# Moving the second sequence's rotation table from the first slab to the second in a two-layer hybrid attention kernel

### What does this kernel compute?

```python
def rope_tables(positions, dim):
    inv_freq = ROPE_THETA ** (-jnp.arange(0, dim, 2, dtype=jnp.float32) / dim)
    ang = positions.astype(jnp.float32)[..., None] * inv_freq   # (B, S, dim/2)
    return jnp.cos(ang), jnp.sin(ang)

def apply_rope(x, cos, sin):
    half = x.shape[-1] // 2
    x1 = x[..., :half].astype(jnp.float32)
    x2 = x[..., half:].astype(jnp.float32)
    out = jnp.concatenate([x1 * cos - x2 * sin, x2 * cos + x1 * sin], axis=-1)
    return out.astype(x.dtype)

def reference(x, p, positions, norm_mix, w_in, ...):
    cos, sin = rope_tables(positions, B_ROPE)
    h = x
    for i in range(DEPTH):
        z = rmsnorm(h, norm_mix[i]) @ w_in[i]
        q_a, k_a, v_a, gate_a, c_q, c_kv, k_rope_raw, gate_b = split_cols(z, IN_SIZES)
        o_a = chunked_relpos_attention(q_a, k_a, v_a, rel_bias[i])
        o_b = mla_attention(c_q, c_kv, k_rope_raw, g_q[i], w_uq[i], g_kv[i], w_ukv[i], cos, sin)
        mixed = jnp.concatenate([o_a * jax.nn.silu(gate_a), o_b * jax.nn.silu(gate_b)], axis=-1)
        h = h + mixed @ w_out[i]
        gate = jax.nn.sigmoid(rmsnorm(h, norm_ple[i]) @ w_pg[i] + b_pg[i])
        h = h + (p[i] @ w_pe[i]) * gate
    return rmsnorm(h, norm_final)
```

### Which lines change?

The second sequence's table is no longer computed in the last 32 steps of slab 0's projections but in steps 9 to 20 of slab 1's, which are mixed with the attention of slab 0. Its angles, its sines and cosines and its negated sines lie in slots 2 to 4 of the latent keys, where before they lay in `MX`, `QB`, `KA` and `PTB`. Its positions are loaded into the same place at the end of slab 0's steps, not at the start of the kernel. The waits of slab 1's keys and queries for the table's way out are replaced by one of slab 2's rotated key. The pace model counts 0.65 us of VectorE for each of these operations.

```diff
@@ Pace.spend
-            elif kind in ("krt", "xout"):
+            elif kind in ("krt", "xout", "rope"):
                 self.on_dve(0.0, 0.65)
@@ project_steps
         if start:
             for k in range(12):
                 steps[k + 1][2].append(("rope", 0, k) if k < 11 else ("sin", 0))
-                steps[end - 32 + k][2].append(("rope", 1, k) if k < 11 else ("sin", 1))
             steps[end - 19][2].append(("bload", 0, 0))
             steps[end - 8][2].extend([("bias", 0, 0), ("bload", 0, 1)])
-            steps[end - 1][2].extend([("bias", 0, 1), ("xload", 0, 2), ("ropeout", 0), ("tables", 0, 1), ("ropeout", 1)])
+            steps[end - 1][2].extend([("bias", 0, 1), ("xload", 0, 2), ("ropeout", 0), ("tables", 0, 1), ("positions",)])
+        if (l, n) == (0, 1):
+            for k in range(12):
+                steps[k + 9][2].append(("rope", 1, k) if k < 11 else ("sin", 1))
+            steps[24][2].append(("ropeout", 1))
@@ scalar_program
                 if kind == "sin":
-                    tab = ONB[:, :] if s[1] == 0 else QB[:, 4096:6144]
+                    tab = ONB[:, :] if s[1] == 0 else CKTf[:, 3072:5120]
+                    ang = MXf[:, 1024:3072] if s[1] == 0 else tab
                     ac.wait_ge(*C.at("drope", s[1], 10))
-                    ac.act(tab.bitcast(F32), MXf[:, 1024:3072].bitcast(F32), AF.Sin).then_inc(*C.up("arope", s[1]))
+                    ac.act(tab.bitcast(F32), ang.bitcast(F32), AF.Sin).then_inc(*C.up("arope", s[1]))
...
                 elif kind == "lq" and s[3] % 2 == 0:
                     _, l, n, hh = s
-                    if (l, n) == (0, 1):
-                        for k in range(4):
-                            ac.wait_ge(*C.at(f"rope1_{k}", 2))
@@ vector_program (the same wait leaves the KA copy and the odd "lq")
             def rope_angle(i, k):
-                pos = (MXf[:, 0:1024] if i == 0 else PTB[:, 1024:2048]).bitcast(I32)
-                ang = MXf[:, 1024:3072].bitcast(F32)
-                ki, kf = PTB[:, 0:1024].bitcast(I32), PTB[:, 0:1024].bitcast(F32)
+                pos = (MXf[:, 0:1024] if i == 0 else CKTf[:, 3072:4096]).bitcast(I32)
+                ang = (MXf[:, 1024:3072] if i == 0 else CKTf[:, 3072:5120]).bitcast(F32)
+                turns = PTB[:, 0:1024] if i == 0 else CKT[:, 2, :]
+                ki, kf = turns.bitcast(I32), turns.bitcast(F32)
                 a0, a1 = ang[:, 0:512], ang[:, 512:1024]
                 if k > 0:
                     dv.wait_ge(*C.at("drope", i, k - 1))
                 if k == 0:
-                    dv.wait_ge(*(C.at("dpar") if i == 0 else C.at("arope", 0)))
+                    dv.wait_ge(*(C.at("dpar") if i == 0 else C.at("dnorm", 0, 1, 3)))
                     dv.wait_ge(*C.at(f"pos{i}", i))
...
             def rope_neg(i):
-                neg = (MXf[:, 3072:4096] if i == 0 else KA[:, 2048:3072]).bitcast(F32)
-                tab = (ONB[:, :] if i == 0 else QB[:, 4096:6144]).bitcast(F32)
+                neg = (MXf[:, 3072:4096] if i == 0 else CKT[:, 2, :]).bitcast(F32)
+                tab = (ONB[:, :] if i == 0 else CKTf[:, 3072:5120]).bitcast(F32)
...
                 elif kind == "krt":
                     _, l, n, h0 = s
+                    if (l, n) == (0, 2):
+                        for k in range(4):
+                            dv.wait_ge(*C.at(f"rope1_{k}", 2))
@@ sync_program
-                    sp.dma(PTB[:, 1024:2048].bitcast(I32),
-                           bass.AP(pos_d.tensor, pos_d[1, 0:1].offset, [[SL, 4], [0, 32], [1, SL]])).then_inc(*C.landed("pos1", 1))
...
+                elif kind == "positions":
+                    sp.wait_ge(*C.at("plat", "absorb", 0, 1))
+                    sp.dma(CKTf[:, 3072:4096].bitcast(I32),
+                           bass.AP(pos_d.tensor, pos_d[1, 0:1].offset, [[SL, 4], [0, 32], [1, SL]])).then_inc(*C.landed("pos1", 1))
                 elif kind == "ropeout":
                     i = s[1]
-                    tab = (ONB[:, :] if i == 0 else QB[:, 4096:6144]).bitcast(F32)
-                    neg = (MXf[:, 3072:4096] if i == 0 else KA[:, 2048:3072]).bitcast(F32)
+                    tab = (ONB[:, :] if i == 0 else CKTf[:, 3072:5120]).bitcast(F32)
+                    neg = (MXf[:, 3072:4096] if i == 0 else CKT[:, 2, :]).bitcast(F32)
```

More of the change, by code:

```diff
@@ L1401, in vector_program @@
                             dv.wait_ge(*C.at("gmem", "qa", l))
-                        if (l, n) == (0, 1):
-                            for k in range(4):
-                                dv.wait_ge(*C.at(f"rope1_{k}", 2))
                         dv.wait_ge(*C.at("pz", l, n, tile))
```

### Where does the old version spend its time?

The page is one execution under the profiler, slowest core; times in us unless marked ns, Lnnn a source line. Parts: engine busy times, 40 slices in busy tenths (PEclk is TensorE's granted clock), DMA queues, the critical chain, the costliest instruction groups (busy, mean ns, idle before and its releaser), DMA issues.

```text
span 2024.5 us, 36669 instructions; the slowest of 8 cores (2011.7 to 2024.5 us)
## 1 busy us (share of the span) xinstructions
PE 1911.7 (94%) x14267; PEld 1043.6 (52%) x14532; DVE 1257.4 (62%) x2725; ACT 1228.9 (61%) x2333; POOL 168.8 (8%) x416
## 2 busy tenths in 40 slices
PE   5889999998999999999989999999999999999996
PEld 2355565654556564444434455555445555555453
DVE  4666655456665544675767757564766755376868
ACT  2466585855658576766634475666546657676664
POOL 5000000000000000001120000000000000000000
PEclk9999999999999999999989999999999999999998
DMA  9422212121211193747742211111211208355523
GB/s 182 125 87 89 64 53 68 46 66 58 90 50 49 38 253 109 230 161 175 183 127 66 76 35 58 49 48 36 74 61 38 61 24 202 129 153 169 163 78 120
DMA packets 84790, 199.43 MB, mean 99 GB/s; under 512 B 9750, under 2 KB 26890, under 8 KB 82058
## 3 DMA queue, kind: packets, MB, share of 16 engines
q1 hardware_dynamic: 75050, 167.19, 25.5%
q0 software_dynamic: 9568, 29.89, 8.7%
HBM read 172.27 MB, written 52.03 MB: 111 GB/s over the span
## 4 chain that ended last, share of the span: by engine, by line
PE 81%; DVE 8%; ACT 5%; DMA 3%; issue 2%; POOL 1%; POOLq 0%; DVEq 0%; SPq 0%
PE psa L104 79%; ACT sb_pt L111 3%; DMA sb_w<-w_in 2%; PE psa L107 1%; DVE sb_pt L115 1%; DVE sb_sc L115 1%; ACT sb_sc L111 1%; DVE sb_mx L123 1%; DVE sb_hb L123 1%; POOL sb_rwc L115 1%; DVE sb_qa L126 1%; DVE sb_sg L123 1%; DMA sb_rb<-rows 1%; DVE sb_pt L123 0%; DVE sb_ona L115 0%
## 5 line engine op out<-in xcount | busy, mean ns | idle before, releaser
L111 ACT ACTIVATE sb_pt<-psa 128x512 bf16<-128x512 f32 (+3 forms) x1248 | 608.4, 556 | 84.9 <-PE psa L104 74.9
L104 PE MATMUL psa<-sb_hb,sb_w 128*128 128x512 bf16 x2495 | 602.8, 383 | 16.9 <-DVE sb_sg L123 5.3
L104 PEld LDWEIGHTS psa<-sb_hb,sb_w 128*128 128x128 bf16 x2560 | 243.6, 99 | 293.4 <-issue 14.8
L104 PE MATMUL psa<-sb_qb,sb_ckt 128*128 128x512 bf16 (+3 forms) x1226 | 323.2, 346 | 7.3 <-DVE sb_mx L123 2.7
L115 DVE TENSOR_TENSOR sb_pt<-sb_pt,sb_eb 128x256 bf16<-128x256 bf16 (+2 forms) x608 | 176.3, 295 | 136.7 <-ACT sb_pt L111 126.0
L104 PE MATMUL psa<-sb_w,sb_hb 128*128 128x512 bf16 x1011 | 241.8, 385 | 6.6 <-DMA sb_w<-w_in 3.9
L104 PE MATMUL psa<-sb_ckvt,sb_pt 128*128 128x129 bf16 x2176 | 224.2, 220 | 8.9 <-POOL sb_pt L132 5.0
L104 PEld LDWEIGHTS psa<-sb_ckvt,sb_pt 128*128 128x128 bf16 x2176 | 168.6, 98 | 99.8 <-POOL sb_pt L132 8.1
L104 PE MATMUL psa<-sb_qa,sb_ka 128*128 128x256 bf16 (+3 forms) x846 | 194.4, 295 | 6.1 <-DVE sb_mx L123 2.6
L104 PEld LDWEIGHTS psa<-sb_va,sb_pt 128*128 128x128 bf16 x2240 | 134.3, 98 | 93.1 <-DVE sb_pt L115 24.5
L111 ACT ACTIVATE sb_sc<-psa 128x512 f32<-128x512 f32 x161 | 96.2, 598 | 133.4 <-PE psa L104 128.4
(11 more groups left out here) (162 smaller groups left out, 2499.3 us busy)
## 6 DMA issues: line engine op xcount, KB each, us to landing
sb_xs<-x SPq DMA_DIRECT2D x72, 256.0 KB, 3.3
mixd<-sb_mx SPq DMA_DIRECT2D x128, 128.0 KB, 1.9
sb_xs<-h SPq DMA_DIRECT2D x56, 256.0 KB, 4.4
sb_w<-w_in POOLq DMA_DIRECT2D x24, 512.0 KB, 12.7
sb_rb<-rows SPq DMA_DIRECT2D x38, 256.0 KB, 3.5
sb_w<-mixd SPq DMA_DIRECT2D x8, 1024.0 KB, 8.5
sb_w<-x SPq DMA_DIRECT2D x16, 512.0 KB, 12.0
h<-sb_w SPq DMA_DIRECT2D x16, 512.0 KB, 6.1
```

The costliest lines, as they stand in the source:

```text
L104: return self.place(lambda h: h.matmul(out, lhsT=lhsT, rhs=rhs, start=start, stop=stop, skip_group_check=skip))
L111: return self.place(lambda h: h.activation(out=out, in_=in_, func=func, scale=scale))
```

### How fast was the old version?

| | before |
|---|---|
| median of 3 runs | 2024.14 us (2023.55 to 2025.42) |
| the profiled execution | 2026.05 us |
| its span on the slowest core | 2024.5 us (cores 2011.7 to 2024.5) |
| TensorE matmuls busy | 1911.7 us, 94% |
| VectorE busy | 1257.4 us, 62% |
| ScalarE busy | 1228.9 us, 61% |
| mean granted TensorE clock of that core | 0.987 |

### What did the forecast say?

DMA was taken to bound the start, VectorE the first slab's table stretch, with little TensorE slack in the second slab. 1.1 + 2.7 + 2.0 - 4 = 1.8 us off 2024.1 gave 2022.3 us, range 2017 to 2027.

### What happened to the run time?

The edit hardly moved the run time (+0.18%).

The changed kernel took 2030.22 us (median of 20 runs) against 2026.55 us for the kernel before, timed beside it. The ratio is 1.0018, with a 95% interval of 1.001 to 1.0026, so the change costs about 3.6 us (2 to 5). The forecast was 1.8 us less.

A forecast was written before the change was run, and what follows sets the result against it.

The forecast's parts named there:

- a gain of 5.8 us in slab 0: Start and first slab: 1.1 us of DMA time, 2.7 us of TensorE idle time and 2.0 us of slow clock.
- a cost of 4 us in slab 1: Second slab: TensorE loses about 4 us, from 2.5 to 7, to 6.4 us of VectorE work and the sine.
- the DMA bandwidth that one 256 KB load frees: Start to about 60 us, DMA-limited: the second positions' leaving frees about 1.1 us at 228 GB/s, all counting.
- TensorE's idle time ahead of the row of scales: First slab: without the table nearly all of TensorE's 3.07 us gap closes, gaining 2.7 us.
- its slow clock behind that: First slab: ten matmuls of 4.47 us would take about 2.2 at full clock; 2 us gained, less sure.
- The prediction's own way to a slower kernel: Clock doesn't come back; second slab loses 8 us, first gives 3.8: 2028.3 us. Slower by over 0.2%: chance 0.13.
- said to stand among exponentials: Second slab, ScalarE: two table loads at 1.28 us each around a 1.06 us sine, 3.6 us in all.
- such a wait: Second slab: VectorE's negation waits for the sine; for some 2.4 us neither engine masks or exponentiates.

The follow-up runs named there:

- the six variants: Changed kernel with: second table left out; positions earlier; negation later; old order; positions and order; those without sine. Ratios to before 0.9972, 1.0019, 1.0011, 1.0012, 1.0005, none.

### Why was the prediction wrong?

The forecast was 1.8 us less; measured were 3.6 us more (2 to 5), in whole runs of some 2027 us. The sum was a gain of 5.8 us in slab 0, from loading the positions later and taking the table off VectorE, less a cost of 4 us in slab 1.

**The gain was right in sum, not in its parts.** Slab 0's attention, which follows all of slab 0's projections, began 6.0 us earlier: 84.9 us against 90.9, mean of eight cores. The forecast had 1.1 us for the DMA bandwidth that one 256 KB load frees (at 228 GB/s), 2.7 us for TensorE's idle time ahead of the row of scales and 2.0 us for its slow clock behind that. The last two were read on one core, core 2. There it was so: the idle time shrank from 3.07 to 0.59 us, and the matmuls behind it ran at the full clock. But only cores 6 and 7 had such a gap too, and only core 7 a slow clock behind it; from the row of scales to the attention the mean of the cores gained 0.6 us, not 2.0.

What the other cores had lost were waits for loads. Before the change five cores waited 2.0 to 4.1 us for the value weights, and on six ScalarE waited for the second slab's inputs, 0.5 to 2.6 us in all, with TensorE waiting for ScalarE behind it; each core had one or the other. The rows of the kernel before, TensorE on core 2 and then ScalarE on core 0:

```profile
48.65 9.37 PE L104 MATMUL psa<-sb_w,sb_hb 128*128 128x512 bf16 x32 [3.89 <-DMA sb_w<-w_in]
```

```profile
61.38 0.63 ACT L111 ACTIVATE sb_sq<-sb_ona 128x512 bf16<-128x512 f32 x1 [1.21 <-DMA sb_ona<-x]
63.34 0.63 ACT L111 ACTIVATE sb_sq<-sb_ona 128x512 bf16<-128x512 f32 x1 [1.33 <-DMA sb_ona<-x]
```

In the trace of the changed kernel no core has either wait. The weights' loads in the first 45 us on core 2, with the median time to landing as the last number, before and then after:

```profile
sb_w<-w_in POOLq DMA_DIRECT2D x12, 512.0 KB, 35.2
```

```profile
sb_w<-w_in POOLq DMA_DIRECT2D x12, 512.0 KB, 25.5
```

The median 512 KB load of weights took 30.1 to 35.2 us to land on the eight cores before, and 24.1 to 27.3 after. In the six variants, none of which has the early load of positions, it took 23.4 to 27.9; none of their 48 cores waited for the value weights, and six waited for the inputs. So the weights landed some 8 us sooner after their issue (25.1 against 33.0, means of the cores), where the forecast had 1.1 us. TensorE's first matmul on these weights moved by only 1.7 us (46.6 to 44.9), because it then waits for a copy on VectorE instead (0.57 us). The early load was the only difference in the plan up to that matmul, but the kernel with it was profiled in one execution only, and no run took it away by itself; how the 6.0 us divide between the load and VectorE's operations stays open. That the three terms added up to 5.8 is partly luck.

**The cost in slab 1 was mis-sized: 4 us in the sum, 8.0 us measured.** This is the main cause of the outcome. From slab 0's attention to slab 2's latent it takes 133.7 us before and 141.7 after. With the second table left out of the changed kernel, and TensorE in the order of before, it takes 134.2 us, and the whole kernel 0.9972 of before (0.9962 to 0.9983), 5.7 us less and not 3.6 more. So the second table, with the order that came with it, costs 7.5 us there, and it eats the whole gain. The 8.0 us are made up like this:

- 3.0 us: the positions land late. The prediction priced them as freed bandwidth at the start and as nothing where they went. On core 2 their load was issued at 91.17 us, behind the first table's twelve writes and two read-backs, and VectorE stood idle for 2.81 us until 105.85. With only this load issued earlier (at about 48 us) the stretch fell from 141.7 to 138.7 us.
- 2.0 us: TensorE's order. The change also has the pace model, which sets the order of TensorE's work, count the table's operations, and the prediction passed over that line. The model then placed slab 1's projection tiles and a statistic ahead of an attention transpose, which waited 1.48 us for its bank. With the model's line put back alone the stretch took 139.7 us.
- Together the two gave 4.2 us, not 5.0. Part of both is the granted clock: TensorE's gaps of 1.5 to 1.8 us were followed by 0.85 over 22.8 us of work on core 2, where it was 1.00 before and again 1.00 with both put right.
- 2.5 us: ScalarE's two table loads, at 1.28 us each. With positions and order put right, and a copy in the sine's place so that the loads leave, the stretch fell from 137.5 to 135.1 us, 1.0 of it ahead of slab 1's latent transposes and 1.4 behind them.
- 1.4 us: what is left, the eleven VectorE operations, the negation, the sine itself and the writes. Between the cores whose clock stayed full it is 1.2 us (134.5 against 133.3).

The last two make 3.9 us (8.1 us with the 4.2, by rounding), so what the prediction priced it priced well. The step that failed is that it took the rest of the change as free: a load moved to a busy queue and a line in a scheduling model.

The prediction's own way to a slower kernel had a loss of 8 us in this slab. The size came out, but not the reason: it was put down to the sine and its table loads in the attention, and the two loads cost 2.5 us. It also went with a gain of 3.8 us in slab 0, which was 6.0.

**The sine was right in size and wrong in place.** It was said to stand among exponentials. On core 2 it ran at 137.96 us, when slab 0's attention was over, and the load that brings the exponential back came 29 us later, at slab 1's attention. The first load costs where TensorE waits for a copy that stands behind it on ScalarE (0.62 us, on every core), the second where TensorE waits for the first exponential (0.87 us on core 2). The Trainium skill, "ScalarE: Activation LUTs", section "What ACT_TABLE_LOAD costs", gives about 1283 ns for the load and 1380 ns of drain with it, 2.66 us a switch. The trace agrees with the first (1.28 us) and shows no second: a value copy ends at 136.65 us, the load runs from 136.67 and the sine from 137.96. Taking both loads away gave 2.5 us, some 1.2 each; two switches at 2.66 us would be 5.3.

**VectorE's longest wait was nearly free.** VectorE stood 4.46 us before the negation, in wait for the sine, and the prediction counted such a wait among its costs. With only the negation put later, slab 1's latent was normalised 3.2 us earlier, yet slab 2's only 0.4 us. From A to B the kernel won 0.2 us. TensorE had value tiles to multiply in that time. The 2.81 us wait for the positions was shorter, but TensorE ran out of work behind it (gaps of 1.59 and 1.79 us) and lost its clock as well.

**Why the positions took 14 us to land** is argued, not tried. The loads around them are late too: the third slab's inputs, 256 KB each, took 11.6 us by the median on core 2. From 97 to 100 us core 2's DMA engines were full; in the stretch just before VectorE could go on they were not:

```profile
97.00:100.00 3.00, 2.67 (x33) 1.70 (x33) 2.20 (x6) 1.78 (x5) 0.15 (x1) 1.00 1.01 226
103.50:105.80 2.30, 2.14 (x14) 0.93 (x11) 0.00 (x0) 0.73 (x3) 0.00 (x0) 1.00 0.13 52
```

The last two numbers are the DMA share and GB/s. A share of 0.13 is two engines of sixteen, at 26 GB/s each. The Trainium skill, "DMA: Bandwidth & Descriptors", section "Why a DMA increments its semaphore by 16 and not by 1", has the rule: a transfer runs on as many engines, at most 16, as divide the slowest dimension of both its access patterns. On the source side that dimension is 4 for the positions and 4 and 2 for the two read-backs of the table. The share of 0.13 fits. If these narrow transfers share their engines, two engines would carry half of one read-back, a quarter of the other, a quarter of the positions and a sixteenth of four input loads, in all 320 KB for each of the two, at 26 GB/s 12.6 us. That is an estimate, and not a firm one: no row shows which engines a transfer used, and from 91.5 to 93.2 us, right behind the issue, a share of 0.14 moved only 19 GB/s. No kernel was run with another shape.

**What stays open.** At slab 2 the changed kernel is 2.1 us behind, in whole runs 3.6 (2 to 5). With positions and order put right it is 2.3 us ahead at slab 2, but the whole kernel shows 1.0005 (0.9993 to 1.0017). Some 1.5 to 3 us come in behind slab 2. The change adds only a wait there, on writes long landed, and nothing points to that wait: from B to the end of the profiled span the kernel before took 1792.6 us (mean of its cores), the changed one 1794.5, and the one without the second table, which lacks the wait too, 1794.2. All eight kernels lie between 1792.6 and 1795.2, each mean uncertain by 1 to 2 us. So it may be scatter, or the one profiled execution of the kernel before may be a lucky one behind B; no run tells.

### What carries over to other kernels?

Price what a change brings at the place where it lands, line by line: the load that moves, the function set that ScalarE must switch to and back from, and the scheduling model that sees the new operations. Leaving the moved work out altogether, in one run, gives both sides of the bargain: here 6 us of gain and 7.5 us of cost. And judge a wait by what the limiting engine has left to do in it, not by its length: 4.46 us were worth 0.2 us, while a wait of 2.81 us, through the gaps and the slower clock that followed it, was worth 3.0. Read a wait on more than one core before it becomes a term of the sum: here the core that was read had a gap that five of the eight didn't have.

### What did the runs show of the hardware?

- A change of ScalarE's function set took 1.28 us of ScalarE's time, with the operations before and behind it 0.02 us away or less, and its way back was paid 29 us later, at the first exponential.
- The length of a gap alone didn't tell TensorE's granted clock (full speed 2.4 GHz, the lower level 1.2 GHz). With gaps of 1.59 and 1.79 us ahead and one of 1.48 us within, on core 2, it averaged 0.85 over 22.8 us. But gaps of 1.49 and 1.31 us, 5 us apart in slab 0 of the changed kernel, left it at 1.00 on all eight cores, and in the kernel before sixteen matmuls ran at full speed behind a gap of 2.58 us on core 6 (3.62 us).
- Behind 8 us and more of attention with no gap over 0.66 us, the clock stayed at 1.00 from 120 to 135 us on six cores of the kernel before and averaged 0.89 on two. Those two took 134.8 us from A to B, the six 133.3.
- A 256 KB load took some 14 us to land while the sixteen DMA engines together were 0.13 busy at the end of that time, moving 52 GB/s.
- With one such load more at the start, worth 1.1 us of bandwidth, the median 512 KB load took 30.1 to 35.2 us to land on eight cores, and 23.4 to 27.9 us without it on eight cores of each of seven kernels. The kernel with it was profiled once.
